# A depthwise convolution on TensorE with 8 shifts of 16 channels on the rows and 4 token phases a matmul, its shifted copies made by way of DRAM

**Trace summary.** One profiled execution on the slowest core, in us unless ns is written; L12 is line 12 of the kernel. 1 busy time (PEld: TensorE's weight loads), 2 busy tenths in 40 slices (PEclk: granted clock), 3 DMA queues, 4 the chain that ended last, 5 costly groups with the idle time before them and its releaser, 6 DMA issues.

```text
span 1573.3 us, 32175 instructions; the slowest of 8 cores (1562.2 to 1573.3 us)
## 1 busy us (share of the span) xinstructions
PE 1504.2 (96%) x10536; PEld 769.6 (49%) x10536; DVE 805.3 (51%) x1757; ACT 808.2 (51%) x1676; POOL 385.9 (25%) x896
## 2 busy tenths in 40 slices
PE   5888999999999999999999999999999999999998
PEld 2543554545545455554555455554555545554443
DVE  5746742367433675235854386244851458413612
ACT  4546475345753458634464337544486344864312
POOL 5321310152111521014311423014210142101210
PEclk9899999999999999999999999999999999999999
DMA  9795878999969998799999999999996999987894
GB/s 176 166 192 130 151 146 186 165 200 188 205 129 172 197 173 178 147 195 195 181 203 220 174 198 200 209 170 190 174 217 136 178 171 155 221 156 155 164 198 100
DMA packets 89122, 277.68 MB, mean 176 GB/s; under 512 B 14048, under 2 KB 21216, under 8 KB 88960
## 3 DMA queue, kind: packets, MB, share of 16 engines
q0 software_dynamic: 57520, 185.91, 74.0%
q1 hardware_dynamic: 31152, 89.67, 17.9%
q10 hardware_dynamic: 288, 0.04, 0.0%
HBM read 421.40 MB, written 33.55 MB: 289 GB/s over the span
## 4 chain that ended last, share of the span: by engine, by line
PE 78%; DMA 7%; DVE 5%; issue 4%; ACT 4%; POOL 1%; DVEq 0%; ACTq 0%; SPq 0%; POOLq 0%
PE ps L1265 24%; PE ps L1248 23%; PE ps L1205 7%; PE ps L968 4%; PE ps L1133 4%; DMA wm<-w_feat 4%; PE ps L945 3%; PE ps L1153 3%; PE ps L1131 2%; PE ps L1074 2%; DMA ws<-ffn_w 1%; DMA wm<-cmp_w 1%; PE ps L929 1%; PE ps L1135 1%; PE ps L1213 1%
## 5 line engine op out<-in xcount | busy, mean ns | idle before, releaser
L1248 PE MATMUL ps<-hT,ws 128*128 128x512 bf16 x2048 | 505.7, 379 | 0.3 <-ACT uT L1346 0.3
L1265 PE MATMUL ps<-ws,fT 128*128 128x512 bf16 x1984 | 501.6, 379 | 2.1 <-DMA ws<-ffn_w 1.6
L882 POOL DMA_DIRECT2D ws<-ffn_w x252 | 136.2, 541 | 839.7 <-PE ps L1265 467.9
L1447 ACT ACTIVATE PT<-ps 128x512 bf16<-128x512 f32 (+3 forms) x544 | 261.0, 494 | 94.5 <-PE ps L1153 61.6
L1248 PEld LDWEIGHTS ps<-hT,ws 128*128 128x128 bf16 x2048 | 178.2, 98 | 164.7 <-issue 0.7
L1265 PEld LDWEIGHTS ps<-ws,fT 128*128 128x128 bf16 x1984 | 175.0, 98 | 161.5 <-issue 4.1
L1530 ACT ACTIVATE yb<-ps 128x512 f32<-128x512 f32 x200 | 119.4, 598 | 156.2 <-PE ps L1248 144.6
L2114 DVE TENSOR_TENSOR fT<-yb 128x512 bf16<-128x512 f32 x200 | 136.3, 697 | 95.5 <-ACT yb L1530 94.7
L1153 PE MATMUL ps<-vaug,PT 128*128 128x65 bf16 x1648 | 139.4, 194 | 1.3 <-DVE uT L1979 0.8
L1153 PEld LDWEIGHTS ps<-vaug,PT 128*128 128x128 bf16 x1648 | 106.3, 98 | 57.6 <-issue 3.5
L1133 PE MATMUL ps<-qx,kslc 128*128 128x512 bf16 (+3 forms) x320 | 111.3, 348 | 4.4 <-ACT PT L1447 4.1
(11 more groups left out here) (304 smaller groups left out, 1957.5 us busy)
## 6 DMA issues: line engine op xcount, KB each, us to landing
ws<-ffn_w POOLq DMA_DIRECT2D x252, 512.0 KB, 12.5
xm<-x SPq DMA_DIRECT2D x32, 512.0 KB, 11.8
x_d<-xm SPq DMA_DIRECT2D x32, 512.0 KB, 8.4
xf<-x_d SPq DMA_DIRECT2D x32, 512.0 KB, 26.0
xm<-x_d SPq DMA_DIRECT2D x32, 512.0 KB, 13.1
wm<-w_out POOLq DMA_DIRECT2D x28, 512.0 KB, 16.1
wm<-w_feat POOLq DMA_DIRECT2D x24, 512.0 KB, 13.9
x_d<-xf SPq DMA_DIRECT2D x16, 512.0 KB, 10.7
```

The source lines that it names most:

```text
L882: dma(out=ffn_slot(v, k), in_=src).then_inc(*ffn_slot_in(v, k).inc("ffn", v, k))
L1248: t = T.matmul(ps[:, 4 + n % 4, :], lhsT=w, rhs=hT2[:, c, :], start=(c == 0), stop=(c == 7))
L1265: t = T.matmul(ps[:, 4 + ti, :], lhsT=fT[:, s8 * 4 + c, ti * 128:(ti + 1) * 128], rhs=slot[:, c * 512:(c + 1) * 512], start=(s8 == 0 and c ...
L1447: A.activation(out=PT[:, N % NPT, 0:ncol], in_=ps[:, n % 2, 0:ncol], func=AF.Exp, scale=SCALE).then_inc(*act_p.inc(N))
```

**Timings so far.**

| | before |
|---|---|
| time, median of 3 runs | 1579.74 us (1579.68 to 1680.92) |
| profiled execution, its own time | 1574.35 us |
| its span, slowest core | 1573.3 us (cores 1562.2 to 1573.3) |
| granted TensorE clock, cores | 0.992 to 0.995 of full speed |
| TensorE matmul busy | 1504.2 us, 96% |
| VectorE, ScalarE, GpSimd busy | 805.3 us (51%), 808.2 us (51%), 385.9 us (25%) |
| chain that ended last | PE 78%, DMA 7%, VectorE 5%, issue 4%, ScalarE 4% |
| DMA | 277.68 MB a core, mean 176 GB/s |

**Reference program.**

```python
def conv_group(a, gate, w, b, ln_g, ln_b):          # CONV_WIDTH = 31, c = 256
    h = a * jax.nn.sigmoid(gate)
    c = h.shape[-1]
    h = lax.conv_general_dilated(h, w[:, None, :], window_strides=(1,), padding=[(CONV_WIDTH - 1, 0)],
                                 dimension_numbers=('NWC', 'WIO', 'NWC'), feature_group_count=c) + b
    return jax.nn.silu(layer_norm(h, ln_g, ln_b))

for l in range(DEPTH):                               # x: (8, 2048, 1024), DEPTH = 2
    h = rms_norm(x, pre_mix_norm[l])
    z = jnp.einsum('bsd,de->bse', h, w_in[l])
    (c_val, c_gate, p_in, s_u, s_v, q, kc, vc, ks, vs, kw, vw, g) = jnp.split(z, splits, axis=-1)
    y_conv = conv_group(c_val, c_gate, conv_w[l], conv_b[l], conv_ln_g[l], conv_ln_b[l])
    y_pool = pool_group(p_in, pool_w[l], pool_scale[l])
    y_sgu = sgu_group(s_u, s_v, sgu_ln_g[l], sgu_ln_b[l], sgu_w[l], sgu_b[l])
    y_nsa = nsa_group(q, kc, vc, ks, vs, kw, vw, g, positions, ...)   # attention, three branches
    mix = jnp.concatenate([y_conv, y_pool, y_sgu, y_nsa], axis=-1)
    x = x + rms_norm(jnp.einsum('bse,ed->bsd', mix, w_out[l]), post_mix_norm[l])
    h = rms_norm(x, pre_ffn_norm[l])
    f = jnp.square(jax.nn.relu(jnp.einsum('bsd,df->bsf', h, ffn_w1[l])))
    x = x + rms_norm(jnp.einsum('bsf,fd->bsd', f, ffn_w2[l]), post_ffn_norm[l])
```

**Modification.** The rows of `RG` now hold 8 shifts of 16 channels, and a matmul gives 4 token phases of 16 channels, again 64 columns: 16 blocks of channels, 5 groups of 8 shifts and one run of 128 positions make 80 matmuls a unit for 128. The first half of the convolution now makes channels 0 to 127 of all tokens, and waits only for its own half of the copies. The copies go from `gT` to a DRAM tensor `g_d` (one transfer for each 128 channels, runs of 276 bytes) and from there in two transfers into `RG`, each 64 partitions of about 2.2 KB: 6 transfers a unit, all issued by SyncE, which waits for the store before it issues the loads. The bands of taps hold 640 for 512 elements a row and build step. The statistics of the layer norm of the convolution come after its second half, four together, since a row's channels are now spread over both halves. `imp` and `nsaT` move into other buffers.

```diff
-    c["c_lane"] = np.tile(np.eye(32, dtype=np.float32), (4, 1))
+    c["c_lane"] = np.tile(np.eye(16, dtype=np.float32), (8, 1))
...
-    "conv_pk": [L, 128, 128], "pool_wd": [L, 128, 256], "sgu_wT": [L, 128, 512], "sgu_b": [L, 512],
+    "conv_pk": [L, 128, 320], "pool_wd": [L, 128, 256], "sgu_wT": [L, 128, 512], "sgu_b": [L, 512],
...
+
+TW = 138
...
-    rows += [(("B", i), 0.68) for i in (2, 3)] + [(("cq", h), 0.3) for h in range(4)] + [(("conv", 0), 1.9), (("conv", 1), 1.9)]
+    rows += [(("B", i), 0.68) for i in (2, 3)] + [(("cq", h), 0.3) for h in range(4)] + [(("conv", 0), 1.3), (("conv", 1), 1.3)]
...
+    g_d = nc.dram_tensor("g_d", [2, 4, 128, TW], BF16, kind="Internal").ap()
...
-        wpk = sb("wpk", [128, 8, 8, 64], BF16)
-        taps = sb("taps", [128, 8, 8, 2], BF16)
-        lane = sb("lane", [128, 32], BF16)
-        RG = sb("RG", [128, 8 * 270], BF16)
-        gT = sb("gT", [128, 2, 544], BF16)
+        wpk = sb("wpk", [128, 16, 5, 64], BF16)
+        taps = sb("taps", [128, 16, 5, 4], BF16)
+        lane = sb("lane", [128, 16], BF16)
+        RG = sb("RG", [128, 16 * TW], BF16)
+        gT = sb("gT", [128, 2, 4 * TW], BF16)
...
-        nsaT = sb("nsaT", [128, 2, 512], BF16)
...
-        imp = sb("imp", [128, 4, 32])
...
-        G = RG[:].rearrange("p (c t) -> p c t", c=8)
-        gP = gT[:].rearrange("p c (a t) -> p c a t", a=2)
+        G = RG[:].rearrange("p (b t) -> p b t", b=16)
+        gP = gT[:].rearrange("p c (a t) -> p c a t", a=4)
+        nsaT = PT[:, 0:2, :]
+        conv_z = tmpA[:].rearrange("p a t -> p (a t)")[:, 0:1024]
+        conv_t = tmpA[:].rearrange("p a t -> p (a t)")[:, 1056:2080]
+        conv_rows = conv_z.rearrange("p (s c) -> p s c", s=4)
...
+        imp = tmpA[:, 3, 0:128].rearrange("p (t j) -> p t j", t=4)
...
-            return tmpA[:, k // 2, 256 * (k % 2):256 * (k % 2) + 256]
+            return conv_rows[:, k, :]
...
-        gcopy = [dma_signal(f"gcopy{ch}") for ch in range(2)]
-        gcopy_p = [dma_signal(f"gcopy_p{ch}") for ch in range(2)]
+        gate_out = [dma_signal(f"gate_out{ch}") for ch in range(2)]
+        shift_in = [dma_signal(f"shift_in{ch}") for ch in range(2)]
...
         def ffn_slot_in(v, k):
             return last_in[k - 28] if v == NU - 1 and k >= 28 else ws_in[(32 * v + k) % NWS]
 
-        def wait_shifted(q, u, ch):
-
-            q.wait_ge(*gcopy[ch].at(u))
-            if u or ch:
-                q.wait_ge(*gcopy_p[ch].at(u))
-
-        def wait_copy(q, u, ch):
+        def store_gate(q, dma, u, ch):
 
             q.wait_ge(*dve_feat.at(u, 2 * ch + 1))
+            if u:
+                q.wait_ge(*shift_in[ch].at(u - 1))
+            dma(out=g_d[ch].rearrange("a p t -> p a t"), in_=gP[:, ch]).then_inc(*gate_out[ch].inc(u))
+
+        def load_shifted(q, dma, u, ch):
+
+            q.wait_ge(*gate_out[ch].at(u))
             if u:
                 q.wait_ge(*pe_conv.at(u - 1, 1))
                 q.wait_ge(*pe_ot.at(u - 1))
+            runs = g_d[ch].rearrange("a (c b) t -> (a c) (b t)", b=8)
+            for late in range(2):
+                dma(out=RG[64 * late:64 * late + 64, 8 * TW * ch:8 * TW * (ch + 1) - late], in_=runs[:, late:8 * TW]).then_inc(*shift_in[ch].inc(u))
 
 
...
-                        if u == 0 and ch == 1:
+                        yield copy_time(u, ch)
+                        store_gate(q, dma, u, ch)
+                        if u == 0 and ch == 0:
                             dma(out=bc[:].rearrange("p a c -> p (a c)"), in_=P["chan"][0].partition_broadcast(128)).then_inc(*bc_in.inc(0))
-                        wait_copy(q, u, ch)
-                        for s in range(4):
-                            for b in range(2 if u or ch else 4):
-                                dma(out=G[32 * s:32 * s + 32, 4 * ch + b, :], in_=gP[32 * b:32 * b + 32, ch, s % 2, s // 2:s // 2 + 270]).then_inc(*gcopy[ch].inc(u))
+                        yield copy_time(u, ch) + (0.011 if u else 0.0)
+                        load_shifted(q, dma, u, ch)
                     if u == 0:
                         for i in range(4):
...
+
+            def copy_time(u, ch):
+                return mt(u, "feat", 2 * ch + 1, 3) if u != 1 else max(mt(1, "feat", 2 * ch + 1, 3), mt(0, "ot", 0, 3 + ch))
...
-                todo += [("copy", ch, mt(u, "feat", 2 * ch + 1, 3) if u != 1 else mt(0, "ot", 0, 3 + ch)) for ch in range(2) if u or ch]
...
-                    elif what == "copy":
-                        wait_copy(q, u, k)
-                        for s in range(4):
-                            for b in range(2, 4):
-                                dma(out=G[32 * s:32 * s + 32, 4 * k + b, :], in_=gP[32 * b:32 * b + 32, k, s % 2, s // 2:s // 2 + 270]).then_inc(*gcopy_p[k].inc(u))
...
                     yield mt(u, "cp", h)
                     if u and h == 3:
                         for ch in range(2):
-                            wait_shifted(q, u, ch)
+                            q.wait_ge(*shift_in[ch].at(u))
                         q.wait_ge(*dve_taps.at(l, 7))
...
                         q.wait_ge(*dve_imp.at(u, "out", 0))
                     else:
                         q.wait_ge(*act_tok.at(0, half))
-                    for ch in range(2):
-                        wait_shifted(q, u, ch)
+                    q.wait_ge(*shift_in[half].at(u))
                     q.wait_ge(*dve_taps.at(l, 7))
-                    o = ps[:, b0 + half, :].rearrange("p (s c) -> p s c", s=2)
+                    o = ps[:, b0 + half, :].rearrange("p (s c) -> p s c", s=4)
                     for b in range(8):
-                        for a in range(8):
-                            t = T.matmul(o[:, :, 32 * b:32 * b + 32], lhsT=G[:, b, 128 * half + 2 * a:128 * half + 2 * a + 128],
-                                         rhs=wpk[:, b, a, :].rearrange("p (s c) -> p s c", s=2), start=(a == 0), stop=(a == 7))
+                        for a in range(5):
+                            t = T.matmul(o[:, :, 16 * b:16 * b + 16], lhsT=G[:, 8 * half + b, 2 * a:2 * a + 128],
+                                         rhs=wpk[:, 8 * half + b, a, :].rearrange("p (s c) -> p s c", s=4), start=(a == 0), stop=(a == 4))
                     t.then_inc(*pe_conv.inc(u, half))
...
-                        A.activation(out=tmpA[:, 2:4, 0:512], in_=tmpA[:, 0:2, 0:512], func=AF.Tanh, scale=0.5).then_inc(*act_conv.inc(u, "t"))
+                        A.activation(out=conv_t, in_=conv_z, func=AF.Tanh, scale=0.5).then_inc(*act_conv.inc(u, "t"))
...
-                    t = A.activation(out=convoT[:, c, :].rearrange("p (h t s) -> p h s t", h=2, s=2), in_=psb[:, 1, 512 * c:512 * c + 512].rearrange("p (h s t) -> p h s t", h=2, s=2),
+                    t = A.activation(out=convoT[:, c, :].rearrange("p (t s) -> p s t", s=4), in_=psb[:, 1, 512 * c:512 * c + 512].rearrange("p (s t) -> p s t", s=4),
...
-                V.memset(gP[:, :, :, 271:272], 0.0)
+                V.memset(gP[:, :, :, 136:138], 0.0)
...
-                V.tensor_tensor(wpk[:, b].rearrange("p a (s c) -> p a s c", s=2), taps[:, b].unsqueeze(3).to_broadcast([128, 8, 2, 32]),
-                                lane[:].unsqueeze(1).unsqueeze(1).to_broadcast([128, 8, 2, 32]), op=ALU.mult).then_inc(*dve_taps.inc(l, b))
+                V.tensor_tensor(wpk[:, 2 * b:2 * b + 2].rearrange("p b a (s c) -> p (b a) s c", s=4),
+                                taps[:, 2 * b:2 * b + 2].rearrange("p b a s -> p (b a) s").unsqueeze(3).to_broadcast([128, 10, 4, 16]),
+                                lane[:].unsqueeze(1).unsqueeze(1).to_broadcast([128, 10, 4, 16]), op=ALU.mult).then_inc(*dve_taps.inc(l, b))
...
                 def history():
                     for ch in range(2):
-                        wait_shifted(q, u - 1, ch)
-                    V.tensor_copy(gP[:, :, :, 0:15], gP[:, :, :, 256:271]).then_inc(*dve_cmp.inc(u, "hist"))
+                        q.wait_ge(*gate_out[ch].at(u - 1))
+                    V.tensor_copy(gP[:, :, :, 0:8], gP[:, :, :, 128:136]).then_inc(*dve_cmp.inc(u, "hist"))
...
                     for ch in range(2):
-                        wait_shifted(q, u - 1, ch)
+                        q.wait_ge(*gate_out[ch].at(u - 1))
...
-                    V.memset(gP[:, :, :, 0:15], 0.0).then_inc(*dve_cmp.inc(u, "hist"))
+                    V.memset(gP[:, :, :, 0:8], 0.0).then_inc(*dve_cmp.inc(u, "hist"))
...
-                    V.scalar_tensor_tensor(gP[:, ch, :, 15:271], gate_of(u, ch).rearrange("p (t a) -> p a t", a=2), 1.0,
-                                           ps[:, b0 + n, :].rearrange("p (t a) -> p a t", a=2), op0=ALU.add, op1=ALU.mult).then_inc(*dve_feat.inc(u, n))
+                    V.scalar_tensor_tensor(gP[:, ch, :, 8:136], gate_of(u, ch).rearrange("p (t a) -> p a t", a=4), 1.0,
+                                           ps[:, b0 + n, :].rearrange("p (t a) -> p a t", a=4), op0=ALU.add, op1=ALU.mult).then_inc(*dve_feat.inc(u, n))
...
```

(59 more changed lines are left out.)

**Predicted.** The prediction took TensorE to bound the kernel where the change acts: 1579.7 us, less 11 for removed matmuls and 1.5 for earlier weight loads, gives about 1567 us, range 1557 to 1578.

**Outcome.** The edit cost 6.3% of the run time.

| | before | after |
|---|---|---|
| time, median (7 runs each) | 1576.94 us | 1676.47 us |
| ratio of after to before | | 1.0627, 95% interval 1.0608 to 1.0645 |
| span of the slowest core in the profile | 1573.3 us | 1673.5 us |
| TensorE matmul busy / not busy | 1504.2 / 69.1 us | 1501.8 / 171.7 us |
| DMA in the chain that ended last | 7% | 22% |

The account below looks back on a forecast made before the run.

Parts of the forecast that it names:

- The step that failed: Shifted copies, unit 7: store and load in sequence end near 1290 us, before TensorE's need at 1304.4, over 10 us to spare.
- unit 0, whose margin the prediction called alike: Shifted copies in unit 0: the convolution starts at 56.6 us, with a margin like that of unit 7.
- The rival that was named, late copies: Loads queue behind SyncE's bulk transfers, landing 9 us late in seven units; about 1630 us; slower by over 2%: 0.05.
- TensorE's saving: Convolution on TensorE: 48 of 128 matmuls removed in each of 8 units, 1.4 us a unit, 11.1 us in all.
- weight loads that GpSimd issues earlier: GpSimd's queue: it loses 120 issues of copies and so issues weight loads earlier, gaining 1 to 2 us.
- off the path: VectorE: the four statistics, placed after the convolution's second half, were claimed to be off the path; no size given.
- the gain went into waits, as foreseen: Unit 0: no other work beside the convolution, so perhaps 1 us of the gain is lost to waits behind it.

**Why the prediction was wrong.**

**The main cause of the outcome: the store of the gated values is made of 512 short runs, and beside the weight stream it takes about 20 us to land instead of about 9.** The forecast was 1567 us for 1579.7, a gain of 0.8%; the kernel took 1676.5 us for 1576.9, a ratio of 1.0627. TensorE waited 94.9 us for the shifted copies. With the same bytes written as 128 contiguous runs and everything else left alone, it waited 1.8 us and the ratio was 0.9974. The length of the runs hardly matters: 512 runs took 20.7 us to land at 276 bytes and 18.4 us at 552; 128 runs took 9.3 us at 276 bytes and 9.7 at 1104.

**The step that failed: "Two such transfers end near 1290, so they should stay hidden with over 10 us to spare".** It meant the store into DRAM and the load behind it, after the gate of the last unit was ready at 1275.5 us. It took the 5.8 us in which a copy of 16.9 KB landed before, 32 runs of 540 bytes, for the landing of a store of 512 runs. A time from issue to landing belongs to a shape of transfer; the row said x136 at 16.9 KB, and the diff had one transfer with as many runs as 16 of those. The profile before held a nearer price, as an estimate: the 8 copies of 32 runs that SyncE issued for one half of the channels took about 5 us to issue and the last landed some 6 us on, so about 11 us for 256 runs, while GpSimd's queue carried the other 256 at the same time. Before, nothing had to land between the gate and the issue of a copy; after, all 512 runs stand in one queue and a load waits for the last of them. In unit 0, whose margin the prediction called alike, TensorE waited 1.4 us for the loads.

**The second half of that step: one chain was counted, but there are two, one behind the other.** SyncE waits for the first store before it issues its loads, and the second store stands behind them in its order. In the last unit it was issued at 1370.6 us for a gate ready at 1357.8, so 12.8 us late. With both stores ahead of both loads the ratio fell from 1.0627 to 1.0255. Order and runs act together: the better order takes 0.037 of the 0.063 away, the shorter landing all of it.

**The rival that was named, late copies, came true in kind, but with another mechanism and a larger size.** It had the loads land late behind bulk transfers on SyncE's queue, TensorE waiting 9 us in each of seven units, at 1630 us; it waited 12.3 to 19.2 us in six. The loads landed in 7.1 and 8.4 us (medians of the two kinds), and SyncE issued nothing for 35 us ahead of the first store of the last unit (its last transfer by 1315.1 us, the store at 1350.1). What competes, as the traces have it, is the weight stream on GpSimd's queue; no run took it away. In unit 1 GpSimd issued no weight load between 104.6 and 137.8 us. The two stores of 512 runs that were issued there landed in 9.2 us (DMA engines 0.65 busy) and 4.6 us (0.19 busy), and with 128 contiguous runs in 5.4 and 2.1 us. In units 2 to 7, beside the stream (engines 1.02 busy around the stores of unit 7), it took 16.0 to 23.2 and 5.9 to 13.7. So the stream slows both kinds, and it makes a further run dearer: 384 runs more cost 2.5 to 3.8 us without it, 11 us with it.

The page "DMA: Bandwidth & Descriptors" of the Trainium skill ("Queues, rings and completion order") states that each DMA engine goes round between the queues it has work for, a packet at a time, and gives about 9 to 17 descriptors as typical for a packet. The profile counts each run of SyncE's store as a packet: 6144 fewer for 384 fewer runs in each of 16 stores. By that rule such a transfer gives way to the other queue once for each run, whatever its length, and the trace agrees with what it implies here: the count set the landing, and the packets of SyncE's queue took only 293 us of the sixteen engines for 289. An estimate fits too: if the runs are spread evenly over 16 engines, a further run costs its engine (20.7 - 9.7) x 16 / 384 = 0.46 us, and by the profile a packet of GpSimd's queue took 71.9% of 1673.5 us x 16 / 53680 = 0.36 us. The same page names 512 bytes as the least transfer for the full rate (Specifications); 552-byte runs landing in 18.4 us show that this was not what bound here.

**A term that was left out: the clock.** After each of the six waits of 12 to 19 us the feed-forward matmuls were slow; in the last unit 16 of them took 5.89 us for 3.62, at a granted clock of 0.50 to begin with, the lower level. Over the span the group of 2048 such matmuls took 517.1 us for 505.7, and 505.6 with the contiguous store, where the waits are gone. So of the 100.2 us between the two profiled spans, 94.9 are waits for the shifted copies and 11.4 the lower clock; the matmuls saved take 11.2 off, and 5 us are left as the sum of small changes. The largest two are waits of TensorE: for VectorE's write of the selection rows (5.6 us for 1.7) and, in unit 0, for ScalarE (5.8 us for 0.6). There SyncE issued the next unit's input only behind the slow copies, at 55.4 us for 47.8, and ScalarE, which works in order, waited for that input ahead of what TensorE needed.

**What was right in mechanism and mis-sized: TensorE's saving.** The sum took 11 us off the end, and 1 to 2 us more from weight loads that GpSimd issues earlier. The convolution's matmuls did fall from 32.5 to 21.3 us busy. But with the long stores gone the kernel took 1568.7 us for 1573.0, a gain of 4.3 us. In that trace TensorE is busy 11.7 us less and idle 7.6 us more:

```profile
PE 1492.5 (95%) x10152; PEld 758.9 (48%) x10152; DVE 811.9 (52%) x1757; ACT 816.2 (52%) x1676; POOL 325.1 (21%) x776
```

The largest single item, 3.9 of the 7.6 us, goes back to a statement that the prediction made in passing, that the four layer-norm statistics after the second half of the convolution are off the path. They stand between that half and VectorE's write of the selection rows, for which TensorE waited 1.7 us before and 5.6 us now. With the statistics put behind that write these waits went to zero, and the ratio to 0.9953 (0.9938 to 0.9968), which just touches the interval of 0.9974 (0.9964 to 0.9984); waits for the feature weights were 3.0 us longer in that trace, so that the worth in time stays open. The gain from earlier weight loads did not show: the wait for the feature weights was 6.1 us before and 6.8 with the contiguous store. In unit 0, with the contiguous store, the gain went into waits, as foreseen: TensorE was 1.3 us ahead of the kernel before as it entered the convolution, 2.8 us shortly behind it, and only 1.4 us after a wait of 2.4 us for the gating product (0.7 before). The gate itself, written in four phases, takes VectorE 1.06 us for 0.69 and brings 0.7 us of the 7.6.

Not settled: how the DMA engines share their time among queues was not observed, only the landing by number of runs, with the stream and in its gap, and the packets' total time; nor was the number of runs separated from how far apart they lie in DRAM. Whether a store in one run a partition can be made to give loads in the right places without moving the short runs to the loads was not tried.

**What to carry to other kernels.**

Cost a DMA of short runs like these (276 to 1104 bytes) by how many separate runs it has and by what streams beside it, not by its bytes or by the landing of another transfer with a different shape; many small copies issued one by one on two queues hide the same count that one big transfer shows in a single landing. When transfers are chained on one in-order queue, write down every issue and landing from the moment the data is ready to the first use, both halves, and compare it with the slack in the timeline. And when work is taken from the bottleneck engine, look at the engine that feeds its next step: what it does in between now ends last.

**What the runs showed of the hardware.**

- Beside a stream of 512 KB weight loads, a store lands later by (20.7 - 9.3) / 384 = 0.030 us for each further run of 276 bytes; in a gap of that stream 512 runs landed in 4.6 and 9.2 us, and 128 runs of 1104 bytes in 2.1 and 5.4.
- On SyncE's queue the profile counts each short run as a packet, on GpSimd's it counted 48 packets for 256 runs of 276 bytes. The 6144 packets more of the short runs took about 4 us of the sixteen DMA engines in all, so a store lands 11 us later by waiting.
- Twice the bytes in as many runs land no later (18.4 us for 20.7), and four times the bytes in 128 runs take 9.7 us for 9.3.
- Splitting the runs over two queues shortens the landing to 14.3 and 13.0 us; it does not halve it.
- TensorE's six idle waits of 12.3 to 19.2 us cost, on top of themselves, 11.4 us by the lower clock behind them.
